# One hybrid decoder step: attention groups in one block, x fetched back in two pieces, the low-rank unit packed

## The edit

The diff has four parts. (1) The three attention blocks become one; at a group's start TensorE waits for the last copied tile, the samples' products and the read outputs of the group before, and the last, empty step of the groups 0 and 1 is dropped. (2) x comes back in two pieces, six of eight rows of tiles after the 17th gate load, the rest after the last product of a gate, as before. (3) The low-rank unit has its 16 columns laid out as high and low parts side by side, four times over, so that two passes per block take the place of three; the products of the gate then run in pairs on rows 0 and 64 of the array. (4) VectorE makes the low part of the opening unit in quarters, and one step (`root_dve`) comes earlier.

```diff
+def rank_parts(u, v):
+    wide = whi[:, v % 2, 0:KD * P].rearrange("p (k r c) -> p k r c", r=P // (2 * GR), c=2 * GR)
+    raw = wraw[:, u % 2, 0:KD * P].rearrange("p (k c) -> p k c", c=P)[:, :, 0:GR]
+    return wide[:, :, :, 0:GR], wide[:, :, :, GR:2 * GR], \
+        raw.unsqueeze(2).to_broadcast([P, KD, P // (2 * GR), GR])
...
@@ head_dve
-            ada_dve(dve, 1, ada1)
             root_dve(dve, 0, tok1)
+            ada_dve(dve, 1, ada1)
...
             for j in range(4):
                 normed(j)
                 if j < 3:
                     ada_dve(dve, 2 * j + 2, ada1)
+                split_lo(dve, 0, j, 4)
                 low(2 * j)
-                if j == 0:
-                    split_lo(dve, 0)
...
@@ head_pe
                 if j == 1:
                     pe.wait_ge(s("vec_ready"), 2)
-                    pe.wait_ge(lo_ready, 1)
...
+        def rank_pe(pe):
+            x = U[U_LR[0]]
+            n, v = x["tile0"], x["i"]
+            pe.wait_ge(lo_ready, v + 1)
+            pe.wait_ge(tile_read[owner[n - 2]], freed[n - 2])
+            for k in range(KD):
+                for a, X in ((0, actH), (1, actH), (0, actL), (1, actL)):
+                    last = pe.matmul(ps[:, 2 * (n % 2) + a, 0:HT], whi[:, v % 2, P * k:P * k + P], X[:, k, a * HT:a * HT + HT],
+                                     start=k == 0 and X is actH, stop=k == KD - 1 and X is actL)
+            last.then_inc(pass_done, 1)
...
@@ gla_in_pe
-                if p in Z_STEP:
-                    n = Z_STEP.index(p)
-                    if n >= 2:
-                        pe.wait_ge(s("g_ready"), n - 1)
-                    pe.matmul(ps[:, 4 + n % 2, :], lrT[0:GR + 1, P * n:P * n + P], wg2, start=True, stop=True)\
-                      .then_inc(s("z_ready"), 1)
+                if p in Z_STEP[::2]:
+                    if p > 0:
+                        pe.wait_ge(s("g_ready"), 2)
+                    for r in range(2):
+                        n = Z_STEP.index(p) + r
+                        pe.matmul(ps[:, 4 + r, :], lrT[RK[r], P * n:P * n + P], wg2[RK[r], :], start=True, stop=True,
+                                  tile_position=(P // 2 * r, 0)).then_inc(s("z_ready"), 1)
...
@@ heads_tok_pe
+            if g > 0:
+                wait_copied(pe, phase(f"att{g - 1}")[-1])
+                pe.wait_ge(s("sc_mul"), NS * g)
+                pe.wait_ge(s("o_read"), 4 * g)
...
@@ attention_steps
-            return HSTEPS[g] + 1 + len(steps(g)) + 2 + 3 * GAPS[g] + NSS[g] + (g < NG - 1)
+            return HSTEPS[g] + 1 + len(steps(g)) + 2 + 3 * GAPS[g] + NSS[g]
...
@@ the blocks
-        for g in range(NG - 1):
-            with nc.Block(no_gpsimd_drain=True) as block:
...
             @block.tensor
             def _(pe):
-                stream_pe(pe, us, attention_pe(pe, g_last, here, join_pe(pe)), n_steps, fine=True)
+                for g in range(g_last):
+                    stream_pe(pe, phase(f"att{g}"), attention_pe(pe, g, AQKV[g]), n_steps[g], fine=g > 0)
+                stream_pe(pe, phase("att2"), attention_pe(pe, g_last, AQKV[g_last % 2], join_pe(pe)), n_steps[g_last], fine=True)
...
-        sg4 = at(FX, 2, T)
+        sg4 = at(FX + (KD - 2) * T, 2, T)
...
                     load_raw(pool, r)
+                    if r == 16:
+                        x_back(pool, 0, KD - 2)
                 pool.wait_ge(s("sg_used"), 2 * KD)
-                pool.dma_start(xT.rearrange("p k t -> p (k t)"), xd).then_inc(s("x_back"), 16)
+                x_back(pool, KD - 2, KD)
...
                         square_dve(dve, 1, 2 * j + m - 1, n2)
+                        if 2 * j + m == KD - 2:
+                            dve.wait_ge(s("x_back_last"), 16)
```

More of the change, by code:

```diff
@@ L246, in program @@
         E0 = 16 * 3
-        E1 = E0 + 16 * 2
+        E1 = E0 + 16 * 6
         E2 = E1 + 16 * 2
@@ L348, in split_hi @@
             c = slice(n * part, n * part + n)
-            ins = act.activation(whi[:, v % 2, c], wraw[:, u % 2, c], ACT.Copy)
+            if U[u]["kind"] == "lr":
+                hi, _, raw = rank_parts(u, v)
+                ins = act.activation(hi, raw, ACT.Copy)
+            else:
+                ins = act.activation(whi[:, v % 2, c], wraw[:, u % 2, c], ACT.Copy)
             if part == parts - 1:
@@ L361, in split_lo @@
                 dve.wait_ge(hi_ready, v + 1)
-            ins = dve.tensor_tensor(wlo[:, v % 2, c], wraw[:, u % 2, c], whi[:, v % 2, c].bitcast(F32), ALU.subtract)
+            if U[u]["kind"] == "lr":
+                hi, lo, raw = rank_parts(u, v)
+                ins = dve.tensor_tensor(lo, raw, hi.bitcast(F32), ALU.subtract)
+            else:
+                ins = dve.tensor_tensor(wlo[:, v % 2, c], wraw[:, u % 2, c], whi[:, v % 2, c].bitcast(F32), ALU.subtract)
             if part == parts - 1:
@@ L727, in head_dve @@
             dve.memset(tok1["v"], 1.0)
-            dve.memset(lrT[0:32, :], 1.0)
+            dve.memset(lrT, 1.0)
             dch.link(dve, dve.memset(scP[:, :, :], 0.0))
@@ L744, in head_dve @@
             mean_dve(dve, ss, tok1)
+            root_dve(dve, 0, tok1)
             ada_dve(dve, 1, ada1)
-            root_dve(dve, 0, tok1)
             ada_turn_dve(dve, 0)
@@ L860, in program @@
         lrT = at(28416, T)
-        wg2 = at(28936, 512, parts=GR + 1)
+        wg2 = at(28936, 512)
+        RK = [slice(P // 2 * r, P // 2 * r + 2 * GR + 1) for r in range(2)]
         za, zb = Bt, X1
@@ L939, in gla_in_pe @@
                     for h in range(GH):
-                        last = pe.matmul(ps[:, 4, NS * h:NS * h + NS], wg2[:, GDK * h:GDK * h + GDK], lrT[0:GR + 1, TP:T],
+                        last = pe.matmul(ps[:, 4, NS * h:NS * h + NS], wg2[RK[0], GDK * h:GDK * h + GDK], lrT[RK[0], TP:T],
                                          start=True, stop=True)
@@ L1253, in _ @@
                 pool.wait_ge(s("late_in"), E0)
-                pool.dma_start(wg2[0:GR, :], w["gla_wg2"]).then_inc(s("late_in"), 16)
-                pool.dma_start(wg2[GR:GR + 1, :], w["gla_bg"].rearrange("(a n) -> a n", a=1)).then_inc(s("late_in"), 16)
+                for r in range(2):
+                    for i in range(2):
+                        row = P // 2 * r + GR * i
+                        pool.dma_start(wg2[row:row + GR, :], w["gla_wg2"]).then_inc(s("late_in"), 16)
+                    row = P // 2 * r + 2 * GR
+                    pool.dma_start(wg2[row:row + 1, :], w["gla_bg"].rearrange("(a n) -> a n", a=1)).then_inc(s("late_in"), 16)
                 pool.wait_ge(s("z_ready"), 1)
@@ L1343, in _ @@
                 act.wait_ge(pass_done, passes[x["tile0"]])
-                act.activation(halves(lrT[0:GR, :]), ps[0:GR, 2 * (x["tile0"] % 2):2 * (x["tile0"] % 2) + 2, 0:HT], ACT.Copy).then_inc(tile_read["act"], 1)
+                b = 2 * (x["tile0"] % 2)
+                act.activation(halves(lrT[0:2 * GR, :]), ps[0:2 * GR, b:b + 2, 0:HT], ACT.Copy)
+                act.activation(halves(lrT[P // 2:P // 2 + 2 * GR, :]), ps[P // 2:P // 2 + 2 * GR, b:b + 2, 0:HT], ACT.Copy)\
+                   .then_inc(tile_read["act"], 1)
                 act.wait_ge(s("x_spilled"), 16)
@@ L1368, in _ @@
                 head_pe(pe)
-                multiply(pe, U_LR[0], actH, actL)
+                rank_pe(pe)
                 ada_pe(pe, N_HEAD)
@@ L1647, in join @@
             def join(c, n):
+                if g == 1 and c < 2:
+                    dve.wait_ge(s(f"g_out{c}"), 32)
                 heads = lambda v: v.rearrange("p (h e) -> p h e", e=AE)
@@ L1826, in turns @@
                 yield from join
-            else:
-                yield
         def attention_pool(pool, g):
@@ L2029, in program @@
             g_last = NG - 1
-            us, here = phase("att2"), AQKV[g_last % 2]
-            n_steps = attention_steps(g_last) + JOIN_STEPS
+            n_steps = [attention_steps(g) + (JOIN_STEPS if g == g_last else 0) for g in range(NG)]
             @block.sync
             def _(sp):
-                stream_sp(sp, us)
+                for g in range(NG):
+                    stream_sp(sp, phase(f"att{g}"))
             @block.gpsimd
             def _(pool):
+                for g in range(g_last):
+                    attention_pool(pool, g)
+                pool.wait_ge(s("q_wide"), NS * g_last)
                 pool.dma_start(sel8, con["sel8"]).then_inc(s("late_in"), 16)
@@ L2067, in _ @@
             def _(act):
-                stream_act(act, us, None, attention_act(act, g_last, join_act(act)), n_steps, fine=True)
+                for g in range(g_last):
+                    stream_act(act, phase(f"att{g}"), AQKV[1 - g], attention_act(act, g), n_steps[g], fine=g > 0)
+                stream_act(act, phase("att2"), None, attention_act(act, g_last, join_act(act)), n_steps[g_last], fine=True)
             @block.vector
             def _(dve):
-                stream_dve(dve, us, attention_dve(dve, g_last, join_dve(dve)), n_steps, fine=True)
+                for g in range(g_last):
```

(11 more changed lines are left out.)

## The program it belongs to

```python
h = modulate(rmsnorm(x, norm1_g), shift1, scale1)
gq, gk, gv, gr, glr, aq, ak, av, ga, gb = split(h @ w_in)
logg = log_sigmoid(glr @ gla_wg2 + gla_bg) / 16       # glr: 16 columns wide
y_a = (rmsnorm(gla(gq, gk, gv, logg)) * silu(gr)) @ w_branch_a
for g, (window, dil) in enumerate(((128, 1), (512, 4), (2048, 16))):
    o_g, lse_g = dilated_attention(aq[g], ak[g], av[g], rel_bias[g])
y_b = sum(softmax(lse) * o) @ w_branch_b
x = x + gate1 * ((sigmoid(ga) * y_a + sigmoid(gb) * y_b) @ w_out)
...                                                    # norm, gated ConvFFN, final norm
```

## The kernel as it stood

| | us |
|---|---|
| median of 3 runs | 1235.52 (1235.21 to 1237.17) |
| profiled execution, its own time | 1235.27 |
| span of its trace | 1233.6 |
| TensorE matmul busy (PE) | 1183.2, 96% |
| VectorE busy (DVE) | 618.4, 50% |
| ScalarE busy (ACT) | 447.9, 36% |
| mean granted TensorE clock | 0.981 |

### Its profile

How to read it: one execution, slowest core, us unless ns; L and a number is a source line. 1 busy time by engine, 2 the same in 40 slices (tenths; PEclk the granted TensorE clock), 3 DMA queues, 4 the chain that set the end, 5 groups by cost and what they waited for, 6 DMA issues and landing times. The chain is left out here.

```text
span 1233.6 us, 23104 instructions
## 1 busy us (share of the span) xinstructions
PE 1183.2 (96%) x9681; PEld 1119.6 (91%) x9681; DVE 618.4 (50%) x1002; ACT 447.9 (36%) x655; POOL 107.3 (9%) x189
## 2 busy tenths in 40 slices
PE   5899999999999999999999999899999999999997
PEld 4788998989999988998987899889999999999997
DVE  3533124555434644475495565457665655643333
ACT  3264233554434432442443443224333333222122
POOL 0000001120010000201310010000110010110000
PEclk8899999999999999999999999898999999999998
DMA  9664449764373223514457574814888887257661
GB/s 300 187 237 143 140 134 355 275 197 150 107 226 113 87 90 93 189 38 152 156 196 221 168 256 156 274 40 124 264 290 266 263 288 238 81 191 236 225 222 69
DMA packets 166016, 229.39 MB, mean 186 GB/s; under 512 B 7644, under 2 KB 148342, under 8 KB 164636
## 3 DMA queue, kind: packets, MB, share of 16 engines
q1 hardware_dynamic: 148704, 123.68, 32.9%
q10 hardware_dynamic: 1700, 54.60, 12.1%
q0 software_dynamic: 15536, 50.01, 12.0%
HBM read 204.58 MB, written 81.87 MB: 232 GB/s over the span
## 5 line engine op out<-in xcount | busy, mean ns | idle before, releaser
L378 PE MATMUL ps<-actH,whi 128*128 128x260 f32 x2064 | 435.1, 292 | 14.2 <-DVE arena L2094 4.3
L378 PE MATMUL ps<-actL,whi 128*128 128x260 f32 x2064 | 418.8, 285 | 0.0
L378 PE MATMUL ps<-actH,wlo 128*128 128x260 f32 x2064 | 418.8, 285 | 0.0
L378 PEld LDWEIGHTS ps<-actH,whi 128*128 128x128 f32 x2064 | 320.9, 191 | 35.7 <-issue 24.3
L378 PEld LDWEIGHTS ps<-actL,whi 128*128 128x128 f32 x2064 | 322.3, 191 | 0.0
L378 PEld LDWEIGHTS ps<-actH,wlo 128*128 128x128 f32 x2064 | 321.7, 191 | 0.0
L362 DVE TENSOR_TENSOR wlo<-wraw,whi 128x512 fp32r<-128x512 f32 (+2 forms) x98 | 141.8, 1458 | 136.4 <-ACT whi L349 125.4
L349 ACT ACTIVATE whi<-wraw 128x512 fp32r<-128x512 f32 (+2 forms) x98 | 119.8, 1242 | 117.7 <-PE ps L378 86.5
L433 ACT ACTIVATE arena<-ps 128x520 f32<-128x520 f32 x74 | 44.4, 600 | 205.3 <-PE ps L378 181.6
L378 PE MATMUL ps<-gH,whi 128*128 128x260 f32 x352 | 71.1, 283 | 0.0
L378 PE MATMUL ps<-gH,wlo 128*128 128x260 f32 x352 | 70.8, 282 | 0.0
(11 more groups left out here) (337 smaller groups left out, 1358.1 us busy)
## 6 DMA issues: line engine op xcount, KB each, us to landing
wraw<-in_w_in SPq DMA_DIRECT2D x38, 1024.0 KB, 5.4
out_win_s<-in_cache_win ACTq DMA_DIRECT2D x16, 2046.0 KB
wraw<-in_w_up SPq DMA_DIRECT2D x44, 512.0 KB, 5.9
out_win_s<-in_cache_win ACTq DMA_DIRECT2D x8, 2044.0 KB
wraw<-in_w_ada SPq DMA_DIRECT2D x14, 1024.0 KB, 5.3
arena<-in_w_ada SPq DMA_DIRECT2D x10, 1024.0 KB, 12.5
raw_gates<-arena SPq DMA_DIRECT2D x24, 260.0 KB, 6.7
arena<-raw_gates POOLq DMA_DIRECT2D x24, 260.0 KB, 4.3
```

Source lines behind the costliest of these rows:

```text
L378: last = pe.matmul(ps[:, 2 * (n % 2) + a, 0:HT], wt, X[:, k0 + j, a * HT:a * HT + HT], start=begin and j == 0 and wt is hi and X is H, sto ...
```

## On the chip

The edit saved 1.0% of the run time.

| | before | after |
|---|---|---|
| median, us | 1236.35 (1235.21 to 1239.87, 4 runs) | 1223.42 (1220.22 to 1226.3, 4 runs) |
| profiled execution, its own time | 1235.27 | 1226.30 |
| span of its trace | 1233.6 | 1224.6 |
| TensorE matmul busy (PE) | 1183.2 | 1180.3 |
| mean granted clock | 0.981 | 0.980 |

The ratio is 0.9895, with a 95% interval of 0.986 to 0.9929: about 13 us faster. The four runs after have mean granted clocks of 0.980, 0.993, 0.980 and 0.989 beside their 1226.30, 1220.22, 1225.94 and 1220.90 us; the trace is that of the slowest of them, so it shows about 9 us of the 13.

What follows compares the result with a forecast made beforehand. TensorE, busy 96% of the span, was taken as the bound, leaving only matmuls or idle stretches to remove. Return of x 6.5, groups 2, opening minus 2: 6.5 us off 1235.5, so 1229.0 us, range 1225 to 1233.5.

Steps and rivals of the forecast that it cites:

- x fetched back early: Output projection: TensorE's 4.26 us idle and about 2.3 us lost to the lower clock both go, 6.5 us gained.
- I count 2 us: Attention groups: without the barriers TensorE's waits of 1.16 and 1.15 us go, new waits lie behind matmuls; 2 us gained.
- The opening nets a loss of 2 us: Opening: late weights and a lower clock cost, paired matmuls give back, dropped low-rank matmuls become waiting; 2 us lost.
- weights that arrive later: Opening: the conditioning weights' load shifts to just ahead of the awaited weights, so TensorE resumes 1 to 2 us later.
- a lower clock behind that wait: Opening: the longer wait may bring the lower clock, as after the previous gap, costing another 1.7 us.
- the 1 us for the pairs: Opening, gate products: running the matmuls in pairs may give back 1 us.

## Afterwards

### Why the prediction was right on x and wrong on the sum

The forecast was 6.5 us less, in a range of 2 to 10.5 us; measured were 12.9 us by the medians (1236.35 to 1223.42 us). Two things make up that gain: x fetched back in two pieces (ratio 0.9951 alone, about 6 us) and the merged attention block together with its dropped step (0.9949 alone, about 6 us). The product of the two is 0.9900, the whole change 0.9895.

**x fetched back early: right.** The forecast took TensorE's gap of 4.26 us before the third tile of the output projection and 2.3 us of lower clock behind it, 6.5 us in all. The fetch before started only here:

```profile
770.83 0.53 POOL L2149 DMA_DIRECT2D arena<-x_feature_major  x1 [17.65 <-DVE arena L2235]
```

After the change its first piece starts at 728.76, some 42 us earlier, more than the forecast's 25, and neither VectorE nor TensorE waits for it. The projection went from 54.25 to 47.72 us in the trace of the whole change and to 47.73 us in that of this part alone: 6.5 us.

**"I count 2 us" for the attention groups: this step failed.** The forecast priced the two barrier waits of 1.16 and 1.15 us and put the dropped empty step at nothing without a reason. With the blocks merged and the step kept, groups 0 and 1 are 2.75 us shorter in the trace, a little more than those two waits; with the step dropped too they are 6.0 us shorter. Group 0 had 33 steps for 32 places between its matmuls, so every step from the second on stood one place, half a tile of matmuls, too early; with 32 steps there is one for each place. At the first scores, before:

```profile
364.67 2.29 DVE L362 TENSOR_TENSOR wlo<-wraw,whi 128x2048 fp32r<-128x2048 f32 x1 [1.44 <-ACT whi L349]
...
365.23 1.47 PE L1514 MATMUL ps<-cst,arena 128*8 128x128 f32 x12
...
369.26 0.58 ACT L1532 ACTIVATE query_parts<-ps 8x512 fp32r<-8x512 f32 x1 [4.62 <-DVE query_pair_choice L1555]
...
370.77 0.57 ACT L1534 ACTIVATE arena<-ps 8x512 f32<-8x512 f32 x1
...
371.40 1.05 PE L1599 MATMUL ps<-arena 64*128 64x128 f32 x8 [1.82 <-ACT arena L1534]
```

and after:

```profile
368.75 1.47 PE L1550 MATMUL ps<-cst,arena 128*8 128x128 f32 x12
...
372.05 0.57 ACT L1570 ACTIVATE arena<-ps 8x512 f32<-8x512 f32 x1
...
373.05 0.71 PE L1635 MATMUL ps<-arena 64*128 64x128 f32 x8
```

The transposes of the new tokens (128*8) come 3.52 us later, the last of ScalarE's copies of them only 1.28 us later, because before the copies waited 4.62 us for VectorE's query tables (`query_pair_choice`), and these stood behind a 2.29 us low part; so the copies are now there when TensorE comes to the scores (64*128). The wait of 1.82 us goes, the three shorter ones of the group (1.8 us together) with it, and the stretch of lower clock behind the first.

Dropping the step without merging the blocks measured 0.9988 (0.9966 to 1.001): group 0 gains 4.4 us, but its last sample product then ends the group, the barrier waits for VectorE (2.26 in place of 1.16 us), the granted clock behind it is 0.53, the lower level, and group 1, with two new waits of 1.18 and 0.48 us, is 3.5 us longer. In the merged block TensorE has the next group's first matmuls to do in that time; only the two waits in group 1 stay. Without the dropped step that group took 99.16 us and with it 101.31 us, so the drop pays in group 0 and costs 2.15 us in group 1.

**"The opening nets a loss of 2 us": the traces show none.** The forecast added 1 to 2 us for weights that arrive later and 1.7 us for a lower clock behind that wait, and took off 1 us for the paired gate matmuls. The first two came: TensorE resumed at 67.96 in place of 66.79, and the clock behind it was at the lower level, which costs 1.6 us (3.2 times 0.49):

```profile
68.90:72.10 3.20, 3.20 (x17) 3.20 (x16) 0.00 (x0) 0.00 (x0) 0.00 (x0) 0.51 0.93 296
```

The mis-sized term was the 1 us for the pairs. One product before, and a pair after, in the timelines:

```profile
69.84 1.12 PE L935 MATMUL ps<-arena 17*128 17x512 f32 x2
```

```profile
72.55 1.13 PE L960 MATMUL ps<-arena 33*128 33x512 f32 x4
```

Two products take the time of one, so two of the four insertions are free, about 1.25 us each (1.05 us to the next matmul, and twice 0.1 us where the row of matmuls is broken): 2.5 us. Of the 1.2 us of later start, 0.5 was there already at the last conditioning product ahead of it, which starts at 47.51 in place of 47.01 (and at 46.12 to 48.11 in kernels whose opening is unchanged). So 0.7 and 1.6 less 2.5 leaves a gain of 0.2 us; counted from that product, the ninth gate step comes after 53.82 us in place of 54.10. With the opening changed alone the kernel took 1.0006 (0.9987 to 1.0024) of the time before, which does not exclude a loss of 2 us by itself. The Trainium skill's page "TensorEngine Tiling (Array Packing)", in "Tiling Modes", says that "Different tiles can execute LdWeights and Matmul in parallel"; this trace agrees, with 1.13 us for a pair beside 1.12 us for one.

**The range was too narrow on the fast side.** 1225 us left no room for a gain in the schedule of the steps, nor for the clock: the same kernel after ran from 1220.22 us at a mean granted clock of 0.993 to 1226.30 us at 0.980. In the trace of after, group 2 is 1.25 us and the norm 1.70 us longer at a lower clock. A lower clock there comes without the parts that could be blamed: the norm's came also with the opening changed alone (9.35 us from the end of the projection to the first FFN matmul, for 8.44 before and 10.57 after) and not with x in two pieces alone (8.36 us), and group 2 took from 106.08 to 109.12 us in the traces of four kernels that have the same code there. Why the clock fell in the one run and not in the other stays open.

### What to carry to other kernels

A count of steps that is one above the places doubles up one place and moves every later step forward; look at what such a shift does to the waits before calling an empty step free. The same shift can pay in one stage and cost in the next, so read it stage by stage. Waits taken away ahead of a barrier can come back as a wait at the barrier, so price the two together, by the engine that arrives last. Work taken off TensorE ahead of a wait for a fetch does not bring the end of that wait forward: it only makes the wait longer.

### What was not expected of the hardware

Two fp32 products of 33 rows on rows 0 and 64 of the array took 1.13 us, one of 17 rows 1.12 us.

Short waits had unequal prices. In the kernel before, the wait of 1.82 us ahead of the scores was followed by a granted clock of 0.55 from 372.4 to 375.3, while behind the barrier wait of 1.16 us it was 1.00:

```profile
372.40:375.30 2.90, 2.90 (x16) 2.90 (x15) 2.80 (x7) 0.91 (x3) 1.41 (x3) 0.55 0.52 157
484.50:488.00 3.50, 3.50 (x31) 3.50 (x31) 0.00 (x0) 1.34 (x3) 0.00 (x0) 1.00 0.02 5
```

So the first wait cost 1.7 times its length (1.3 us more, 2.9 times 0.45).

The same wait did not always cost the same. In group 2 TensorE waits 1.73 to 1.75 us for ScalarE in every kernel here. In the 3 us behind it the granted clock was 1.00 in four traces and 0.65 to 0.71 in the other four. Before, and with x in two pieces alone, which leaves group 2 as it is:

```profile
623.63:626.63 3.00, 3.00 (x26) 2.86 (x26) 2.83 (x9) 1.77 (x5) 0.00 (x0) 1.00 0.00 0
624.07:627.10 3.03, 3.03 (x18) 3.03 (x19) 2.86 (x9) 1.76 (x5) 0.00 (x0) 0.65 0.00 0
```

The Trainium skill's page "TensorE: Matmul & The Clock Gate", in "What's actually happening", says that the gate goes by how busy the array was recently and that its effect varies from run to run; the 0.980 to 0.993 of the four runs after, and the two clocks behind one wait, agree with that.
